# Moving SBUF buffers of a two-layer decoder by 64, 128 or 160 bytes

## The chip, the cores and the metric

The kernel runs on one core of one Trainium2 chip. The metric is device time in microseconds of one execution, as the median of several runs. A profile of one execution shows each engine's instructions: PE is the matmul engine (TensorE) and PEld its weight loads, DVE the VectorE, ACT the ScalarE, POOL the GpSimd, SP the SyncE that issues the DMAs.

## The reference

The reference runs two decoder layers on 256 tokens of width 1024, in float32.

```python
for l in range(DEPTH):                                  # two layers
    proj = x @ (a_w_in_first if l == 0 else b_w_in[l - N_A_LAYERS])
    # layer 0: 12-head recurrence with decay (rwkv7_time_mix); layer 1: stick-breaking attention
    mo = memory_attention(q_mem, mem, mem_kv[l])        # 4 heads over 256 memory tokens
    mix = jnp.concatenate([tok, mo], axis=-1) @ w_o[l]
    x = layer_norm(DEEPNORM_ALPHA * x + mix, ln[l, 0], ln[l, 1])
    if l % 2 == 0:
        ff = swiglu(x, ffn_gate_up[l // 2], ffn_down[l // 2])      # dense, width 2816
    else:
        ff = moe_swiglu(x, router[l // 2], exp_gate_up[l // 2], exp_down[l // 2])   # top 2 of 8
    x = layer_norm(DEEPNORM_ALPHA * x + ff, ln[l, 2], ln[l, 3])
    if l == N_A_LAYERS - 1:
        kv = x @ w_kv_shared                            # keys and values of layer 1
```

`swiglu(x, wgu, wd)` is `(silu(gate) * up) @ wd` with `gate, up = split(x @ wgu)`.

## The kernel before

Each weight product is written as three float32r matmuls. Both operands are split into a high part and the rest: `product` (L746) issues high x high, high x low and low x high into one PSUM bank. A matmul call is `mm(out, stationary, moving)` (L743, so L744 is the line of nearly every matmul in the profile); each one loads its stationary operand (128 columns of 512 bytes per partition) and streams the moving one (256 or 512 columns) past it. In the profile's names the moving operand stands first: `bank<-exp_w_hi,gathered_hi` streams `exp_w_hi` past the stationary `gathered_hi`.

The work goes through these stages in order:

- *Slabs.* 33 weight matrices of 1024 x 256 columns ("slabs"): four for the memory's keys and values, the rest for the input projections, the output projections and the shared keys and values. A slab is 48 matmuls of 256 columns (8 row blocks k, 2 halves, 3 products). The weights lie in two rings of pieces, `w_hi` and `w_lo`. The other operand is `mem_hi`/`mem_lo` for the first four slabs and `operand_hi`/`operand_lo` (`TH`, `TL`) for all others. In some slabs the operand is stationary and the weights are moving, in others it is the reverse (argument `channels` of `a_slab`, L769). Memory slabs 0 and 2 stream `mem`, 1 and 3 hold it stationary.
- *Dense feed-forward.* 22 steps. Each has 48 matmuls of 256 columns with `TH`/`TL` stationary and the gate and up weights moving, two transposes of the hidden block, and 12 matmuls of 512 columns with `ffn_ht_hi`/`ffn_ht_lo` stationary and the down weights moving.
- *Experts.* 8 passes, one for each expert, of 11 steps. A pass gathers the chosen tokens' rows (`DI` picks them out of `TH` and `TL`) into `gathered_hi`/`gathered_lo` (`XGH`, `XGL`). A step has 24 matmuls of 512 columns with `gathered` stationary and `exp_w_hi`/`exp_w_lo` moving (gate and up), two transposes, and 12 matmuls of 512 columns with `exp_ht_hi`/`exp_ht_lo` stationary and again `exp_w` moving (down). The scatter back streams `out_hi`/`out_lo` past the stationary `dispatch_t`.

In all these stages SP brings raw weights by DMA into slots of `raw`, ACT copies a piece to its high part, DVE subtracts to get the low part, and PE uses both. Semaphores count pieces: SP waits until DVE has finished with a slot, ACT until PE has used a ring place, PE until DVE has written the low part. Each engine's program is written out in order.

Between the first slabs and the dense part lies the recurrence of layer 0, a chain of small matmuls with ACT, DVE and POOL work between them; between layer 1's slabs lies the stick-breaking attention.

SBUF addresses are given out by hand. `Region` (L128) hands out buffers one behind the other, each rounded up to 32 bytes; `main` starts at the first free byte of a partition, which is byte 16512 = 129 x 128 in this program. Buffers of different stages share addresses: `Region(free_at, limit)` (L219, L266, L278) and `Region(mk_at, limit)` (L285) start where `main` ends or where `mem_keys` starts. From these calls the offsets of the buffers within a 128-byte line follow:

| buffer | before | after |
|---|---|---|
| `raw`, `w_hi`, `w_lo`, `exp_w_hi`, `exp_w_lo`, `exp_ht_hi`, `exp_ht_lo`, `x_tok` | 0 | 0 |
| `mem_hi`, `mem_lo` | 64 | 64 |
| `operand_hi`, `operand_lo` | 0 | 64 |
| `ident`, masks, `ln_rows`, `probs` (moved by 128 bytes) | 0 | 0 |
| `ones` (moved by 128 bytes) | 64 | 64 |
| `mem_keys`, `mem_values`, `q_mem` | 96 | 0 |
| `gathered_hi`, `gathered_lo`, `dispatch`, `dispatch_t`, `out_hi`, `out_lo` | 96 | 0 |
| `ffn_silu`, `ffn_h`, `ffn_ht_hi`, `ffn_ht_lo` | 96 | 0 |
| `softplus`, `weights_t`, `rhs`, `solved`, `level_times_inverse` | 96 | 0 |
| `decay_from`, `square`, `k_factor`, `rk` | 0 | 32 |

Within a buffer, the 128-column cuts of an operand and the 256- or 512-column cuts of the weights start at multiples of 512 bytes, so the offset in the table is that of every such operand.

Of the kernel before, what the change touches and what calls it, by code (L numbers as in the profile page):

```python
# [116 lines left out]
def program(nc, x, mem, a_w_in_first, a_mu_first, a_vec, a_w_up, a_a_up, a_g_up, a_r_k, b_w_in,  # L117
            w_kv_shared, mem_kv, w_o, ln, ffn_gate_up, ffn_down, router, exp_gate_up, exp_down, out):
    with ExitStack() as ctx:
# [3 lines left out]
        base = nc.sbuf_base  # L123
        end = nc.sbuf_usable_end
        ctx.enter_context(nc.sbuf_tensor("arena", [P, (end - base) // 4 - 16], F32))
        base = (base + 31) // 32 * 32

        class Region:  # L128


            def __init__(self, at, limit):
                self.at, self.limit = at, limit

            def __call__(self, name, shape, dt=F32):
                n = 4
                for s in shape[1:]:
                    n *= s
                t = nc.alloc_sbuf_tensor_at(name, shape, dt, offset=self.at)
                self.at += (n + 31) // 32 * 32
                assert self.at <= self.limit, (name, self.at - self.limit)  # L140
                return t


        main = Region(base, end - 64)
# [3 lines left out]

        X = main("x_tok", [P, NT, D])
        th_at = main.at  # L150
        TH = main("operand_hi", [P, KT, T], F32R)
        TL = main("operand_lo", [P, KT, T], F32R)
        gb_at = main.at
        GB = main("ln_rows", [P, 2, D])
        ID = main("ident", [P, P])
# [26 lines left out]
        BM = main("mid", [P, 2, TILES, NT])  # L182
        WM = main("w_mid", [P, TILES])
        SC = main("state_scale", [P, TILES])
        mk_at = main.at
        MK = main("mem_keys", [P, 2, 2, T])
        MVA = main("mem_values", [P, 2, NT, T])
# [373 lines left out]
        def w_o_bank(a):  # L561
            return bank[3 if a == 17 else a % 2]
# [3 lines left out]
        def y_of(g):  # L566

            at = HD * 4 * (g % 3)
            return Y[:, g // 3, at:at + 4 * HD]
# [52 lines left out]

        XH = TH[:, :, :].rearrange("p k t -> p (k t)")
        XL = TL[:, :, :].rearrange("p k t -> p (k t)")

# [116 lines left out]
        def _(pe):  # L742
# [3 lines left out]
            def product(out, lh, ll, rh, rl, start, stop):  # L746


                mm(out, lh, rh, start, False)
                mm(out, lh, rl, False, False)  # L750
                return mm(out, ll, rh, False, stop)
# [17 lines left out]
            def a_slab(a, channels, oh, ol, before=None):  # L769

                s = slabs[A_IDX[a]]
                if a >= 2:

                    if A_KIND[a - 2] != "dve":
                        pe.wait_ge(a_act, A_ACT[a - 2])
                    if A_KIND[a - 2] != "act":
                        pe.wait_ge(a_dve, A_DVE[a - 2])
                for pc in range(2):
                    q = s.first + pc
                    pe.wait_ge(lo_done, q + 1)  # L780
                    wh = WH[:, q % PIECES, :].rearrange("p (k c) -> p k c", k=4)
                    wl = WL[:, q % PIECES, :].rearrange("p (k c) -> p k c", k=4)
                    for kk in range(4):
                        k = 4 * pc + kk
                        if before:
                            before(k)
                        for m in range(2):
                            o = bank[a % 2][:, T * m:T * m + T]
                            cut = slice(P * m, P * m + P)
                            first = k == 0 and m == 0  # L790
                            if channels:
                                last = product(o, wh[:, kk, cut], wl[:, kk, cut], oh[:, k, :], ol[:, k, :],
                                               first, k == KT - 1)
                            else:
                                last = product(o, oh[:, k, cut], ol[:, k, cut], wh[:, kk, :], wl[:, kk, :],
                                               first, k == KT - 1)
                    last.then_inc(piece_used, 1)

            def columns_split(name):

                def before(k):
                    if k % 2 == 0:
                        wait_emptied(pe, name, k // 2)
                return before
# [84 lines left out]
            for a in range(4, 16):  # L889
                if a < 15:  # L890
                    a_slab(a, True, TH, TL, columns_split("tr1") if a == 4 else None)
                if 5 <= a <= 7:
# [213 lines left out]
            def joined(a, ks):  # L1106

                first = slabs[A_IDX[a]].first
                if a == 15:
                    wait_emptied(pe, "yt", 1)  # L1110
                elif a == 16:
                    wait_emptied(pe, "yt", 0)
                else:
                    wait_emptied(pe, "yt", 3)
                for k in ks:
                    cat_made(k)
                    pe.wait_ge(lo_done, first + k // 4 + 1)
                    wh = WH[:, (first + k // 4) % PIECES, :].rearrange("p (k c) -> p k c", k=4)
                    wl = WL[:, (first + k // 4) % PIECES, :].rearrange("p (k c) -> p k c", k=4)
                    for m in range(NT):  # L1120
                        cut = slice(P * m, P * m + P)
                        last = product(w_o_bank(a)[:, T * m:T * m + T], TH[:, k, cut], TL[:, k, cut], wh[:, k % 4, :],
                                       wl[:, k % 4, :], k == (6 if a == 15 else 0) and m == 0, False)
                return last
# [68 lines left out]
            joined(17, (5,)).then_inc(piece_used, 1)  # L1193
            a_slab(18, False, TH, TL)

# [23 lines left out]
            for f in range(FT + 1):  # L1219
# [5 lines left out]
                for pc in range(2):  # L1225
                    if f < FT:
# [4 lines left out]
                        for kk in range(4):  # L1231
# [3 lines left out]
                            for t in range(NT):  # L1235
                                cut = slice(P * t, P * t + P)
                                last = product(bank[f % 2][:, T * t:T * t + T], TH[:, k, cut], TL[:, k, cut],
                                               wh[:, kk, :], wl[:, kk, :], k == 0 and t == 0, k == KT - 1)
# [28 lines left out]
            for a in range(19, 29):  # L1267
                a_slab(a, a not in (23, 24, 25), TH, TL, columns_split("tr3") if a == 19 else None)
                if a == MEM1:
# [183 lines left out]
        def _(act):  # L1453
            def copy(out, in_):
                return nc.scalar.activation(out, in_, ACT.Copy)  # L1455
# [194 lines left out]
            def outputs(g):  # L1650
                act.wait_ge(sol_mm, SOL_N * g + 5)
                if g < 3:
                    if g == 0:
                        act.wait_ge(state_zero, 1)
                    for n in range(2):
                        i = 2 * g + n
                        for hd, rows in enumerate(HALVES):
                            nc.scalar.activation(S0[rows, i, hd, :], bank[6][rows, 4 * HD + HD * n:5 * HD + HD * n], ACT.Identity,
                                                 scale=SC[rows, i:i + 1])
                copy(y_of(g), bank[6][:, 0:4 * HD]).then_inc(sol_act, 1)  # L1660
# [231 lines left out]
        def _(dve):  # L1892
# [3 lines left out]
            def chain(ins):  # L1896
                chained[0] += 1
                return ins.then_inc(dve_chain, 1)

            def settle():  # L1900

                dve.wait_ge(dve_chain, chained[0])
# [79 lines left out]
            def chunks(t):  # L1982
                return t.rearrange("p (c t) -> p c t", c=NT)

            def products(i):
# [8 lines left out]
                chain(v.tensor_tensor(chunks(BT[:, i, :]), chunks(BT[:, i, :]), AR[:, i, :, 0, :], ALU.mult))  # L1994
                chain(v.tensor_tensor(SC[:, i:i + 1], EW[:, i % 2, 0, P:P + 1], WM[:, i:i + 1], ALU.mult))
                settle()
# [672 lines left out]
```

## Time and profile before

| | us |
|---|---|
| median of 3 runs (1446.46 to 1446.95) | 1446.64 |
| profiled execution | 1446.53 |
| its span, first to last instruction | 1444.8 |
| PE busy | 1403.4 |
| DVE busy | 1074.4 |
| ACT busy | 858.6 |

The profiled execution lasted 1.7 us longer than the span of its instructions, which lies around them. A matmul's busy time and mean duration include the depth of the engine's pipeline: consecutive matmuls overlap, and their ends are modelled. What a matmul costs in a stream of them is the distance from its start to the next one's start, which the timeline shows. The granted clock of the PE is given as a share of full speed: 1.00 is 2.4 GHz.

### The profile page before, as it was taken

The page shows a single profiled execution, that of the slowest core. Times are in us where ns is not written, and L with a number is a line of the kernel's source. Part 1 is how long each engine was busy: PE and PEld are TensorE (multiplying, and loading weights), DVE is VectorE, ACT ScalarE, POOL GpSimd, SP SyncE. Part 2 cuts the span into 40 slices and gives each one's busy share as a digit, 9 for nine tenths or more (in the row PEclk, how much of TensorE's full clock was granted, in tenths as well). Part 3 has the DMA queues.
Part 4 walks back from the last instruction along what each step waited for, and adds up shares of the span by engine and source line. Part 5 has one row for each costly group of instructions (what it writes and reads, how often), then busy time and mean ns, then how long its engine had stood idle before and what let it go on. Part 6 is the DMA issues. An engine that isn't in the chain of part 4 may idle for free.

```text
span 1444.8 us, 22324 instructions
## 1 busy us (share of the span) xinstructions
PE 1403.4 (97%) x8327; PEld 1183.4 (82%) x8327; DVE 1074.4 (74%) x1233; ACT 858.6 (59%) x993; POOL 89.7 (6%) x126
## 2 busy tenths in 40 slices
PE   7999999999999999999999999999999999999995
PEld 7887788899998986878888888888888888888884
DVE  4477766655555643488888888898898888888887
ACT  4554444344443447257777777777767777777772
POOL 1353021000000003000000000000000000000000
PEclk9999999999999999999999999999999999999998
DMA  9430025765543420659899999999999999999991
GB/s 307 149 122 29 2 64 159 218 215 179 175 132 117 163 71 0 226 183 358 286 367 367 310 366 367 311 366 337 338 366 310 367 366 310 366 366 310 366 363 61
DMA packets 293712, 355.20 MB, mean 246 GB/s; under 512 B 7116, under 2 KB 266250, under 8 KB 293642
## 3 DMA queue, kind: packets, MB, share of 16 engines
q1 hardware_dynamic: 293642, 354.25, 73.4%
q8 instruction: 46, 0.75, 0.2%
q14 instruction: 24, 0.20, 0.0%
HBM read 353.17 MB, written 1.05 MB: 245 GB/s over the span
## 4 chain that ended last, share of the span: by engine, by line
PE 92%; DVE 5%; ACT 1%; issue 1%; DMA 0%; POOL 0%; SPq 0%; DVEq 0%
PE bank L744 90%; PE bank L1401 1%; PE bank L765 0%; DVE x_tok L2253 0%; DVE operand_lo L1917 0%; DVE bn L2235 0%; DVE inverse L2110 0%; DMA ln_rows<-in_mem 0%; DVE products L2107 0%; PE bank L1247 0%; DVE w_lo L1912 0%; PE bank L873 0%; DVE exp_w_lo L2340 0%; DVE x_tok L2258 0%; ACT operand_hi L1455 0%
## 5 line engine op out<-in xcount | busy, mean ns | idle before, releaser
L2340 DVE TENSOR_TENSOR exp_w_lo<-raw,exp_w_hi 128x2048 fp32r<-128x2048 f32 x264 | 599.8, 2289 | 74.2 <-ACT exp_w_hi L1455 73.0
L1455 ACT ACTIVATE exp_w_hi<-raw 128x2048 fp32r<-128x2048 f32 x264 | 498.7, 1911 | 18.9 <-PE bank L744 18.9
L744 PE MATMUL bank<-exp_w_hi,gathered_hi 128*128 128x512 f32 x704 | 286.8, 407 | 0.0
L744 PE MATMUL bank<-exp_w_lo,gathered_hi 128*128 128x512 f32 x704 | 279.0, 396 | 0.0
L744 PE MATMUL bank<-exp_w_hi,gathered_lo 128*128 128x512 f32 x704 | 278.5, 396 | 0.0
L1912 DVE TENSOR_TENSOR w_lo<-raw,w_hi 128x1024 fp32r<-128x1024 f32 x132 | 157.5, 1228 | 55.9 <-ACT w_hi L1455 55.5
L744 PEld LDWEIGHTS bank<-exp_w_hi,gathered_lo 128*128 128x128 f32 x704 | 132.6, 188 | 32.4
L744 PEld LDWEIGHTS bank<-exp_w_lo,gathered_hi 128*128 128x128 f32 x704 | 133.2, 189 | 28.2
L744 PEld LDWEIGHTS bank<-exp_w_hi,gathered_hi 128*128 128x128 f32 x704 | 132.8, 189 | 28.1
L744 PE MATMUL bank<-w_hi,operand_hi 128*128 128x256 f32 x528 | 152.0, 288 | 2.9 <-DVE x_tok L2228 1.6
L744 PE MATMUL bank<-w_lo,operand_hi 128*128 128x256 f32 x528 | 149.1, 282 | 0.0
L744 PE MATMUL bank<-w_hi,operand_lo 128*128 128x256 f32 x528 | 149.1, 282 | 0.0
L1455 ACT ACTIVATE w_hi<-raw 128x1024 fp32r<-128x1024 f32 x132 | 133.5, 1054 | 24.1 <-PE bank L744 22.8
L744 PE MATMUL bank<-exp_w_hi,exp_ht_hi 128*128 128x512 f32 x352 | 137.6, 391 | 0.9 <-DVE exp_ht_lo L1917 0.9
L744 PE MATMUL bank<-exp_w_hi,exp_ht_lo 128*128 128x512 f32 x352 | 137.5, 391 | 0.0
L744 PE MATMUL bank<-exp_w_lo,exp_ht_hi 128*128 128x512 f32 x352 | 137.0, 389 | 0.0
L1455 ACT ACTIVATE exp_ht_hi<-bank 128x256 fp32r<-128x256 f32 x88 | 33.8, 385 | 121.4 <-PE bank L1401 121.4
L744 PEld LDWEIGHTS bank<-w_hi,operand_hi 128*128 128x128 f32 x528 | 100.7, 191 | 6.4 <-DVE x_tok L2228 1.8
L744 PEld LDWEIGHTS bank<-w_lo,operand_hi 128*128 128x128 f32 x528 | 100.9, 191 | 0.9
L744 PEld LDWEIGHTS bank<-w_hi,operand_lo 128*128 128x128 f32 x528 | 100.8, 191 | 0.0
L744 PE MATMUL bank<-operand_hi,w_hi 128*128 128x256 f32 x288 | 83.8, 291 | 0.2 <-DVE operand_lo L1917 0.2
L744 PE MATMUL bank<-operand_hi,w_lo 128*128 128x256 f32 x288 | 82.2, 285 | 0.0
(344 smaller groups left out, 1952.8 us busy)
## 6 DMA issues: line engine op xcount, KB each, us to landing
raw<-in_exp_gate_up SPq DMA_DIRECT2D x176, 1024.0 KB, 9.4
raw<-in_exp_down SPq DMA_DIRECT2D x88, 1024.0 KB, 11.5
raw<-in_ffn_gate_up SPq DMA_DIRECT2D x44, 512.0 KB, 5.3
raw<-in_a_w_in_first SPq DMA_DIRECT2D x11, 1024.0 KB, 5.4
raw<-in_ffn_down SPq DMA_DIRECT2D x22, 512.0 KB, 6.2
raw<-in_w_o SPq DMA_DIRECT2D x8, 1024.0 KB, 5.1
raw<-in_w_kv_shared SPq DMA_DIRECT2D x6, 1024.0 KB, 4.9
raw<-in_mem_kv SPq DMA_DIRECT2D x4, 1024.0 KB, 10.3
```

Of the source, the lines that this page charges most:

```text
L744: return nc.tensor.matmul(out, lhsT, rhs, start=start, stop=stop, skip_group_check=True)
L1401: last = nc.tensor.transpose(bank[4 + 3 * ((j - 1) % 2)][:, P * q:P * q + P], EH[:, P * q:P * q + P], ID[:, :])
L1455: return nc.scalar.activation(out, in_, ACT.Copy)
L1912: v.tensor_tensor(WL[:, q % PIECES, :], RAW[:, at:at + PIECE], WH[:, q % PIECES, :].bitcast(F32), ALU.subtract).then_inc(lo_done, 1)
L2340: v.tensor_tensor(MWL[:, RING_AT[r], :], RAW[:, at:at + MPIECE], MWH[:, RING_AT[r], :].bitcast(F32), ALU.subtract).then_inc(lo_done, 1)
```

## The change

The change moves buffers and nothing else: every engine has the same instructions in the same order, with other addresses. `at_line(n)` moves a region's next address up to n bytes behind a 128-byte line. It is called three times: ahead of `operand_hi` with 64, behind `operand_lo` with 0, and behind the small tables (ahead of `mem_keys`) with 0. The new rounding of `base` leaves it at 16512, which is on a line already. `levels` and `inverse0`, `inverse1`, which share the operand's place in the recurrence, keep their addresses (their region starts at `th_at`).

```diff
--- before.py
+++ after.py
@@ -123,13 +123,16 @@
         base = nc.sbuf_base
         end = nc.sbuf_usable_end
         ctx.enter_context(nc.sbuf_tensor("arena", [P, (end - base) // 4 - 16], F32))
-        base = (base + 31) // 32 * 32
+        base = (base + 127) // 128 * 128
 
         class Region:
 
 
             def __init__(self, at, limit):
                 self.at, self.limit = at, limit
+
+            def at_line(self, bytes_in=0):
+                self.at += (bytes_in - self.at) % 128
 
             def __call__(self, name, shape, dt=F32):
                 n = 4
@@ -148,8 +151,10 @@
 
         X = main("x_tok", [P, NT, D])
         th_at = main.at
+        main.at_line(64)
         TH = main("operand_hi", [P, KT, T], F32R)
         TL = main("operand_lo", [P, KT, T], F32R)
+        main.at_line()
         gb_at = main.at
         GB = main("ln_rows", [P, 2, D])
         ID = main("ident", [P, P])
@@ -182,6 +187,7 @@
         BM = main("mid", [P, 2, TILES, NT])
         WM = main("w_mid", [P, TILES])
         SC = main("state_scale", [P, TILES])
+        main.at_line()
         mk_at = main.at
         MK = main("mem_keys", [P, 2, 2, T])
         MVA = main("mem_values", [P, 2, NT, T])
```

## Rows read from the trace of the kernel before

**Rows 1.** The page: span, busy time, chain of waits.
```profile
span 1444.8 us, 22324 instructions
...
PE 1403.4 (97%) x8327; PEld 1183.4 (82%) x8327; DVE 1074.4 (74%) x1233; ACT 858.6 (59%) x993; POOL 89.7 (6%) x126
...
PE 92%; DVE 5%; ACT 1%; issue 1%; DMA 0%; POOL 0%; SPq 0%; DVEq 0%
```

**Rows 2.** Groups by shape on PE: xcount | busy us, mean ns; moving before stationary.
```profile
L744 PE MATMUL bank<-exp_w_hi,gathered_hi 128*128 128x512 f32 x704 | 286.8, 407 | 0.0
L744 PE MATMUL bank<-exp_w_lo,gathered_hi 128*128 128x512 f32 x704 | 279.0, 396 | 0.0
L744 PE MATMUL bank<-exp_w_hi,gathered_lo 128*128 128x512 f32 x704 | 278.5, 396 | 0.0
L744 PE MATMUL bank<-w_hi,operand_hi 128*128 128x256 f32 x528 | 152.0, 288 | 2.9 <-DVE x_tok L2228 1.6 <-DVE operand_lo L1917 0.9 <-DVE y_norm_chan L2143 0.3
...
L744 PE MATMUL bank<-exp_w_hi,exp_ht_hi 128*128 128x512 f32 x352 | 137.6, 391 | 0.9 <-DVE exp_ht_lo L1917 0.9
...
L744 PE MATMUL bank<-exp_w_lo,exp_ht_hi 128*128 128x512 f32 x352 | 137.0, 389 | 0.0
L744 PE MATMUL bank<-operand_hi,w_hi 128*128 128x256 f32 x288 | 83.8, 291 | 0.2 <-DVE operand_lo L1917 0.2
...
L744 PE MATMUL bank<-w_hi,ffn_ht_hi 128*128 128x512 f32 x88 | 34.8, 396 | 0.9 <-DVE ffn_ht_lo L1917 0.9
...
L744 PE MATMUL bank<-out_hi,dispatch_t 128*128 128x512 f32 x36 | 14.3, 397 | 0.4 <-DVE out_lo L2411 0.3
...
L744 PE MATMUL bank<-w_hi,mem_hi 128*128 128x256 f32 x32 | 8.9, 279 | 0.0
```

**Rows 3.** Timeline of PE, an expert: start us, duration us, instruction.
```profile
884.58 0.39 PE L744 MATMUL bank<-exp_w_lo,gathered_hi 128*128 128x512 f32 x1
...
886.91 0.39 PE L744 MATMUL bank<-exp_w_hi,gathered_lo 128*128 128x512 f32 x1
...
887.37 0.39 PE L744 MATMUL bank<-exp_w_lo,exp_ht_hi 128*128 128x512 f32 x1
...
889.63 0.40 PE L744 MATMUL bank<-exp_w_hi,exp_ht_lo 128*128 128x512 f32 x1
```

**Rows 4.** Timeline of PE, dense feed-forward.
```profile
384.10 0.40 PE L744 MATMUL bank<-w_lo,ffn_ht_hi 128*128 128x512 f32 x1
...
386.44 0.40 PE L744 MATMUL bank<-w_hi,ffn_ht_lo 128*128 128x512 f32 x1
...
387.86 0.28 PE L744 MATMUL bank<-w_lo,operand_hi 128*128 128x256 f32 x1
...
389.30 0.28 PE L744 MATMUL bank<-w_lo,operand_hi 128*128 128x256 f32 x1
```

**Rows 5.** Timeline of PE, first and last matmuls of memory slabs.
```profile
22.13 0.28 PE L744 MATMUL bank<-w_hi,mem_hi 128*128 128x256 f32 x1
...
27.79 0.28 PE L744 MATMUL bank<-mem_hi,w_hi 128*128 128x256 f32 x1
...
33.44 0.28 PE L744 MATMUL bank<-w_hi,mem_hi 128*128 128x256 f32 x1
...
38.78 0.28 PE L744 MATMUL bank<-w_hi,mem_lo 128*128 128x256 f32 x1
```

**Rows 6.** Timeline of PE, router logits.
```profile
613.00 0.28 PE L744 MATMUL bank<-operand_hi,router_hi 128*8 128x256 f32 x1
...
614.02 0.28 PE L744 MATMUL bank<-operand_hi,router_hi 128*8 128x256 f32 x1
```

**Rows 7.** Windows, expert stage: length, busy (count) by engine, PEclk, DMA share, GB/s.
```profile
628.00:1432.00 804.00, 802.30 (x3685) 654.44 (x3684) 702.49 (x565) 572.42 (x493) 10.87 (x16) 1.00 0.98 335
940.00:1000.00 60.00, 60.00 (x268) 48.66 (x267) 53.97 (x39) 43.36 (x36) 1.37 (x2) 1.00 1.08 367
```

**Rows 8.** Waits of ACT, expert stage: us in total, times, longest.
```profile
ACT exp_w_hi L1455 <- PE bank L744: 18.9, 24, 1.5
```

## The prediction

> **What bounds the kernel now.** I read the page first. PE is busy 1403.4 of 1444.8 us and the chain that ended last is 92% PE [rows 1], so the kernel is a stream of matmuls, and the time of one matmul in a stream times their number is nearly all of it. In the expert stage, 804 us long, PE is busy 802.3 us at a granted clock of 1.00 [rows 7]; it waits for nobody there. So the next view is the groups by shape on PE, which tell how many matmuls hold which buffers and how long one takes [rows 2], and then the timeline, since only the distance from start to start is the cost of one in a stream [rows 3 to 6]. The change touches no instruction. It can act only through where an operand starts within a 128-byte line, and the kernel before holds the same shapes at several offsets: a comparison made within one trace.
>
> **512 columns.** In an expert's step the gate-up matmuls have a stationary operand (`gathered`) at byte 96 of a line, the down matmuls one (`exp_ht`) at byte 0; shape, clock, moving ring and neighbours in time are the same. From 884.58 to 886.91 lie ten distances: 2.33 us, 233 ns each. From 887.37 to 889.63 lie ten: 2.26 us, 226 ns each [rows 3]. In the dense part the down matmuls have `ffn_ht` at 96, and ten distances from 384.10 to 386.44 are 2.34 us, 234 ns [rows 4]. There the job is that of `exp_ht`, and the figure is that of `gathered`. So it is the offset and not the job that costs about 7 ns. The groups' means say the same more coarsely: 396 ns for `gathered` and `ffn_ht`, 389 to 391 for `exp_ht` [rows 2].
>
> The change puts both on byte 0. `gathered` has three groups of 704, 2112 matmuls. At 7 ns that is 14.8 us; at the 5 ns between 396 and 391 it is 10.6 us. I take 6.5 ns, since the matmuls beside transposes need not gain all of it: 2112 x 6.5 = 13.7 us. `ffn_ht` has three products of 88 each [rows 2], 264 matmuls; at 7 ns, 1.8 us. The scatter, 36 of `out_hi` at 397 ns [rows 2] and as many of `out_lo`, goes from 96 and 96 to 0 and 0; at 6 ns, 0.4 us.
>
> **256 columns.** The slabs and the dense gate-up have `operand` at byte 0 and the weights at 0. From 387.86 to 389.30 lie twelve distances, 1.44 us, 120 ns each [rows 4]. The memory slabs are the same code with `mem` at byte 64, which is where `operand` goes. The slab from 22.13 to 27.79 has 48 distances, 5.66 us, 118 ns; the next, with the roles exchanged, 5.65 us to 33.44, 118 ns; the last, 47 distances to 38.78, 5.34 us, 114 ns [rows 5]. The first of them is left out, since it begins with waits. So byte 64 gives 118 or 114. The router's matmuls, with the same 256 moving columns of `operand` at byte 0 but only 8 stationary ones to load, come every 113 ns (nine from 613.00 to 614.02) [rows 6]: 113 is what the moving operand needs by itself, and the excess at 120 comes from reading a wide stationary operand beside it. At byte 64 that excess is sometimes gone and sometimes a third gone. Why one slab is at 114 and two at 118 the trace does not tell; I take the mean of the three slabs, (117.9 + 117.7 + 113.6) / 3 = 116.4, that is 3.6 ns gained, and keep 0 and 6.5 as ends.
>
> Three groups of 528 and three of 288 [rows 2] are 2448 matmuls: 2448 x 3.6 = 8.8 us (ends 0 and 15.9). Of these, 528 are in the 11 slabs ahead of the recurrence, where POOL and DVE work is also awaited; I count half of their 1.9 us as lost: 7.8 us.
>
> **What costs or changes nothing.** The rounding of the base moves nothing. The gather streams 128 columns of `dispatch`, 256 matmuls in all (8 passes of 32), whose both operands move; at 3 ns either way it is under 1 us. `decay_from`, `square`, `k_factor` and `rk` go from byte 0 to 32; they are read by POOL and DVE a dozen times each, so that even 20 ns apiece would be 1 us, partly beside PE's work. I count these at 0, with plus or minus 1 us. That a faster PE finds its weights ready is likely: the expert stage moves 335 GB/s on the mean, while where the DMA runs without a break it moves 367 [rows 7], so transfers alone would need 804 x 335 / 367 = 734 us, and the predicted stage, about 790, leaves 56 us. ACT's splits wait for PE to free a ring place, 18.9 us in all, and for no DMA [rows 8]; DVE is busy 702 of 804 us [rows 7], 89% of 790.
>
> Sum: 13.7 + 1.8 + 0.4 + 7.8 = 23.7 us off the profiled 1446.53 (span 1444.8 and 1.7 around it), which is 0.1 below the median shown. That is 1422.8, or 1423.
>
> **A rule that speaks against it.** Rows 2 to 5 show matmuls of one shape that differ by 5 to 7 ns with their operands' offsets. The Trainium skill (TensorE: Matmul & The Clock Gate, Part 2: What happens when you issue a matmul) says that PE has two independent SBUF read ports, one for the streaming operand and one for the weight load. The Trainium skill (SBUF — State Buffer, Specifications (TRN2)) gives lines of 16 bytes, of which 0, 64 and 96 are all multiples. By these two the offsets would not matter and the sum would be 0, which is the time of rival 3; the traced distances of 226 and 234 ns do not agree.
>
> **The rivals.**
> 1. *Byte 64 always gives the 114 of the last memory slab.* Then the 256-column part is 15.9 less 1.7 = 14.2, and with 14.8 for `gathered` the sum is 31: 1415. For it: the router's 113 is the floor, so 114 is possible. Against: two slabs of three.
> 2. *The expert stage is soon bound by its transfers.* Where the DMA runs without a break it is at 367 GB/s while PE, busy 60 of 60 us, keeps pace with it [rows 7]; if what it falls behind is not made good at the ends of the passes, the 13.7 and the 0.4 are lost, and the sum is 9.6: 1437. Also here: byte 64 gives nothing, which leaves 1431. Against: the 56 us of room.
> 3. *Nothing changes*, because `exp_ht` owes its 226 ns to its place behind the gate-up run and not to byte 0, and the memory slabs owe theirs to the quiet engines around them. Then 1446.5. Against: `ffn_ht`, in the same place, is at 234.
> 4. *Slower.* Two operands both on byte 0 cost 256 columns 7 ns over the 113 [rows 4, 6]. If the gate-up matmuls fall into that pattern, at twice the columns twice the 7, each would take 226 + 14 = 240 ns, 6 to 7 more than now: 2112 x 6.5 = 13.7 us and 1.8 of `ffn_ht` lost, against 7.8 gained: 7.7 us, 1454. It decides where the distance at 0 and 0 is above 234 ns; `exp_ht` at 226 is the evidence against it.
>
> **How the numbers follow.** The forecast, with byte 64 between 114 and 118 and the 512-column gain whole, has 0.58; rival 1, 0.18; rival 2, 0.14; rival 3, 0.05; rival 4, 0.05. The predicted time is the forecast's 1423. Its own range is 1417 to 1430 (10.6 or 14.8 for `gathered`, 118 or 115 for byte 64, the small buffers). The range wanted takes in rival 1 and most of rival 2, 1411 to 1436, which leaves out some 0.16. What a measurement can tell from no change is 0.2%, 2.9 us: faster 0.9, same 0.05, slower 0.05.
>
> **What the profile after would show.** Distances of 226 to 228 ns for `gathered` and `ffn_ht`, and means of 389 to 391; 114 to 118 for `operand`, steady within a run. If `gathered` stays at 233, the offset was not the cause; if it drops and PE shows waits for `exp_w_lo`, rival 2 holds. If `operand` stays at 120, the memory slabs were no measure for it. The recurrence should take as long as before.

## The result, and the profile after

The changed kernel runs in 1436.55 us (median of 4 runs, 1434.59 to 1436.85), the kernel before in 1446.8 us (4 runs, 1446.46 to 1448.15). The ratio over all runs is 0.9925, with a 95% interval of 0.9907 to 0.9942. The gain is 10.3 us where 23.7 were forecast, and the time lies just above the range of 1411 to 1436.

The page of the profile after (the profiled execution took 1436.54 us) answers to [rows 1]: PE's busy time fell by 10.7 us and the span by 10.0, and PE is 92% of the chain as before.

```profile
span 1434.8 us, 22324 instructions
...
PE 1392.7 (97%) x8327; PEld 1174.9 (82%) x8327; DVE 1074.8 (75%) x1233; ACT 858.2 (60%) x993; POOL 89.8 (6%) x126
...
PE 92%; DVE 5%; ACT 1%; issue 1%; DMA 0%; POOL 0%; SPq 0%; DVEq 0%
```

The groups by shape on PE (line, operation, moving and stationary operand, xcount | busy us, mean ns of one) answer to [rows 2]. All lines of the kernel have moved down by six.

```profile
L750 PE MATMUL bank<-exp_w_hi,gathered_hi 128*128 128x512 f32 x704 | 286.4, 407 | 0.0
L750 PE MATMUL bank<-exp_w_lo,gathered_hi 128*128 128x512 f32 x704 | 278.2, 395 | 0.0
L750 PE MATMUL bank<-exp_w_hi,gathered_lo 128*128 128x512 f32 x704 | 277.9, 395 | 0.0
L750 PE MATMUL bank<-w_hi,operand_hi 128*128 128x256 f32 x528 | 149.1, 282 | 3.0 <-DVE x_tok L2234 1.6 <-DVE operand_lo L1923 0.9 <-DVE y_norm_chan L2149 0.3
...
L750 PE MATMUL bank<-exp_w_hi,exp_ht_hi 128*128 128x512 f32 x352 | 137.9, 392 | 0.9 <-DVE exp_ht_lo L1923 0.9
...
L750 PE MATMUL bank<-operand_hi,w_hi 128*128 128x256 f32 x288 | 83.0, 288 | 0.2 <-DVE operand_lo L1923 0.2
...
L750 PE MATMUL bank<-w_hi,ffn_ht_hi 128*128 128x512 f32 x88 | 34.9, 396 | 0.9 <-DVE ffn_ht_lo L1923 0.9
```

`gathered` went from 396 to 395 and `ffn_ht` stayed at 396, where 389 to 391 were forecast for both. `operand` stationary went from 288 to 282. The timeline of PE (start us, duration us) tells the distances. First an expert's step, which answers to [rows 3]:

```profile
877.43 0.39 PE L750 MATMUL bank<-exp_w_hi,exp_ht_hi 128*128 128x512 f32 x1
...
879.93 0.40 PE L750 MATMUL bank<-exp_w_hi,exp_ht_lo 128*128 128x512 f32 x1
880.16 0.40 PE L750 MATMUL bank<-exp_w_hi,gathered_hi 128*128 128x512 f32 x1
...
882.72 0.39 PE L750 MATMUL bank<-exp_w_hi,gathered_lo 128*128 128x512 f32 x1
```

Each pair lies eleven distances apart: `exp_ht` 2.50 us, 227 ns each, as before; `gathered` 2.56 us, 233 each, as before (the median over all of them is 232 where it was 234). Then the dense part, which answers to [rows 4]:

```profile
385.56 0.28 PE L750 MATMUL bank<-w_lo,operand_hi 128*128 128x256 f32 x1
...
387.03 0.28 PE L750 MATMUL bank<-w_hi,operand_lo 128*128 128x256 f32 x1
387.15 0.39 PE L750 MATMUL bank<-w_hi,ffn_ht_hi 128*128 128x512 f32 x1
...
389.71 0.40 PE L750 MATMUL bank<-w_hi,ffn_ht_lo 128*128 128x512 f32 x1
389.94 0.28 PE L750 MATMUL bank<-w_hi,operand_hi 128*128 128x256 f32 x1
...
391.99 0.28 PE L750 MATMUL bank<-w_hi,operand_hi 128*128 128x256 f32 x1
```

`ffn_ht` has eleven distances in 2.56 us, 233 each (234 before). `operand` in the run behind the transposes has 13 in 1.47 us, 113 each; behind a run of `ffn_ht` 18 in 2.05 us, 114 each. Before it was 120.

Summed over all matmuls by the distance to the next start, `operand` stationary or moving takes 11.1 us less than before, `gathered` 2.1 less, `ffn_ht` 0.15 less. Half of `gathered`'s 2.1 us lies in the first expert pass, where the clock was at half for 3.4 us (619.8 to 623.3) and not for 6.8 (627.2 to 634.1); in the seven other passes its distances fell from 437.1 to 436.1 us, 0.6 ns a matmul. Something else gave back 2.6 us. This table cuts both spans at the starts of the same matmuls (us; the column for e7 belongs to an experiment below):

| part, from the start of one matmul to that of another | before | after | e7 |
|---|---|---|---|
| up to the first `ffn_ht` (memory slabs, layer 0's first part) | 278.8 | 276.8 | 275.6 |
| first to last `w_hi,ffn_ht_hi` (dense part) | 181.4 | 176.0 | 176.0 |
| slabs between, up to the first `q_chan,k_chan` | 81.3 | 79.1 | 79.1 |
| stick-breaking, up to the last `weights_t,vk_tok` | 37.3 | 39.9 | 37.0 |
| slabs, router, gather, up to the first `gathered` | 49.5 | 47.9 | 47.9 |
| first expert pass | 102.7 | 101.6 | 100.7 |
| the next six passes | 600.6 | 599.9 | 593.2 |
| last pass to the end | 113.2 | 113.4 | 112.0 |

The stick-breaking stage lost its 2.6 us to the clock. The windows (from:to, length, PE busy with its count, granted clock, DMA share, GB/s) of before, the whole stage first, then 5 us across the point where the clock falls:

```profile
541.50:579.00 37.50, 34.91 (x168) 0.91 0.00 0
...
540.00:545.00 5.00, 2.39 (x19) 1.00 0.00 0
545.00:550.00 5.00, 4.82 (x14) 0.53 0.00 0
```

and of after:

```profile
532.00:572.00 40.00, 37.41 (x168) 0.83 0.00 0
...
529.50:534.50 5.00, 3.37 (x28) 1.00 0.00 0
534.50:539.50 5.00, 3.84 (x11) 0.50 0.00 0
```

In both PE begins to wait between small matmuls (2.39 and 3.37 us busy of 5) and the clock then goes to half, 1.2 GHz. It stayed there for 6.8 us before (545.3 to 552.1) and for 13.7 us after (534.5 to 548.2): 0.91 and 0.83 on the mean of the stage.

### The profile page after: what moved, and what is told of

Read it like the earlier page. It is cut to its first block, busy times and chain, and to the rows that moved or that the text cites. A ratio compares the mean times of both kernels' runs of the same rounds, so it can differ in the third digit from the quotient of the medians.

```text
span 1434.8 us, 22324 instructions
## 1 busy us (share of the span) xinstructions
PE 1392.7 (97%) x8327; PEld 1174.9 (82%) x8327; DVE 1074.8 (75%) x1233; ACT 858.2 (60%) x993; POOL 89.8 (6%) x126
## 4 chain that ended last, share of the span: by engine, by line
PE 92%; DVE 5%; ACT 1%; issue 1%; DMA 0%; POOL 0%; SPq 0%; DVEq 0%
PE bank L750 90%; PE bank L1407 1%; PE bank L771 0%; DMA ln_rows<-in_mem 0%; DVE x_tok L2259 0%; DVE operand_lo L1923 0%; DVE bn L2241 0%; DVE inverse L2116 0%; DVE products L2113 0%; PE bank L1253 0%; DVE w_lo L1918 0%; PE bank L879 0%; DVE exp_w_lo L2346 0%; DVE x_tok L2264 0%; ACT operand_hi L1461 0%
## 5 line engine op out<-in xcount | busy, mean ns | idle before, releaser
L750 PE MATMUL bank<-w_hi,operand_hi 128*128 128x256 f32 x528 | 149.1, 282 | 3.0 <-DVE x_tok L2234 1.6
L750 PE MATMUL bank<-w_lo,operand_hi 128*128 128x256 f32 x528 | 146.2, 277 | 0.0
L750 PE MATMUL bank<-w_hi,operand_lo 128*128 128x256 f32 x528 | 146.1, 277 | 0.0
```

Of the source, the lines that this page charges most:

```text
L750: return nc.tensor.matmul(out, lhsT, rhs, start=start, stop=stop, skip_group_check=True)
```

## The experiments

The table of places in front was counted within 128 bytes. Counted within 256, by the same calls, the rings `w_hi`, `w_lo`, `exp_w_hi`, `exp_w_lo` and also `exp_ht` lie at 128 (the first free byte is 129 x 128, an odd number of lines); `mem` lies at 192; `operand` was at 128 and is at 192 now; `gathered`, `ffn_ht` and the scatter's buffers were at 96 and are at 0 now. So `gathered` stands 128 bytes from where `exp_ht` stands, though both are on a line.

That gives the main theory (A): for 512 columns what counts is where the stationary operand starts within 256 bytes, seen from the moving one. Rivals: the place doesn't matter, and the job or the neighbours make the 7 ns; or the absolute place counts and not that relative to the weights. All experiments but the last two were one run each, against one run of the kernel before on the same chip (1445.44, 1445.57 or 1446.29 us). The five runs of e10 spread over 5.7 us, so the total of a single run settles little; the readings below go by the distances and stretches of the traces. The experiments use one helper beside `at_line`, which is the same with 256 in place of 128:

```diff
+            def at_256(self, bytes_in):
+                self.at += (bytes_in - self.at) % 256
```

### e1: the small region at 128 of 256 bytes

```diff
         SC = main("state_scale", [P, TILES])
-        main.at_line()
+        main.at_256(128)
         mk_at = main.at
```

> The kernel after, with every buffer behind the small tables moved up by another 128 bytes: gathered, ffn_ht, out and dispatch then lie at byte 128 of 256, where exp_ht and all weights lie already; in the kernel after they lie at byte 0 of 256. Theory A (what counts is the place of the stationary operand relative to the moving one within 256 bytes, not within 128): gathered and ffn_ht fall from 232 ns from start to start to the 227 ns of exp_ht; 2112 x 5 + 264 x 5 ns = 12 us less than the kernel after, about 1424.5. Theory B (exp_ht is faster since it lies near the weights, at 92 KB, and gathered and ffn_ht at 213 KB): no change, 232 ns, 1436.5. Theory C (it is the order of the work around exp_ht): no change either.

Measured: 1429.28 us (before 1445.44). Timeline of PE, expert and dense part:

```profile
876.31 0.39 PE L753 MATMUL bank<-exp_w_hi,exp_ht_hi 128*128 128x512 f32 x1
...
878.80 0.39 PE L753 MATMUL bank<-exp_w_hi,exp_ht_lo 128*128 128x512 f32 x1
879.03 0.39 PE L753 MATMUL bank<-exp_w_hi,gathered_hi 128*128 128x512 f32 x1
...
881.52 0.39 PE L753 MATMUL bank<-exp_w_hi,gathered_lo 128*128 128x512 f32 x1
...
387.39 0.40 PE L753 MATMUL bank<-w_hi,ffn_ht_hi 128*128 128x512 f32 x1
...
389.92 0.39 PE L753 MATMUL bank<-w_hi,ffn_ht_lo 128*128 128x512 f32 x1
390.14 0.28 PE L753 MATMUL bank<-w_hi,operand_hi 128*128 128x256 f32 x1
...
391.91 0.28 PE L753 MATMUL bank<-w_hi,operand_hi 128*128 128x256 f32 x1
```

`gathered` now takes 226 ns (eleven distances in 2.49 us), exactly as `exp_ht` in front of it. A pass takes 98.85 us against 99.99 in after. `ffn_ht` takes 230, on the median 231, 228 and 227 in its three products. But `operand` behind it is at 118 (15 distances in 1.77 us) where after had 114, so that the dense part takes 177.2 us against 176.0: the faster run of 512 columns made the run of 256 columns behind it slower. The total is 4.8 us above theory A's 1424.5: by its distances `gathered` takes 7.0 us less than in after, where 10.6 were expected, and `operand` 2.5 more. `gathered` lies as far from the weights as in after, so theory B falls, and the order of the work is the same, so theory C falls too.

### e2: the same region at 192

The edit is that of e1 with 192 in place of 128.

> The kernel after, with every buffer behind the small tables at byte 192 of 256, 64 behind the weights' place, as the operand of the slabs has it now. Theory A: what 64 bytes of distance did for 256 columns (120 to 113 ns) it does for 512 as well, or at least does not harm: gathered and ffn_ht between 227 and 230 ns, 1424 to 1432. Theories B and C: 232 ns, 1436.5.

Measured: 1439.45 us (before 1445.44). The timeline of PE in an expert:

```profile
881.06 0.40 PE L753 MATMUL bank<-exp_w_hi,gathered_hi 128*128 128x512 f32 x1
...
883.63 0.40 PE L753 MATMUL bank<-exp_w_hi,gathered_lo 128*128 128x512 f32 x1
```

Eleven distances in 2.57 us: `gathered` takes 234 ns, 64 bytes away from the weights' place (on the median 235, 235 and 233 in its three products); a pass takes 100.4 us. So what was expected of theory A here, 227 to 230 ns, missed: a distance of 64 bytes, which helps 256 columns, does not help 512.

### e3: only `exp_ht` moved, by 128 bytes

```diff
+        mh.at_256(0)
         EHH = mh("exp_ht_hi", [P, 2, MW], F32R)
```

> The kernel after, with exp_ht_hi and exp_ht_lo alone moved up by 128 bytes, from byte 128 of 256 (the weights' place) to byte 0 (the place of gathered in the kernel after). Theory A: exp_ht rises from 227 to 232 ns, 1056 x 5 ns = 5 us slower than the kernel after, about 1442. Theories B and C: exp_ht stays at 227 ns and the time at 1436.5.

Measured: 1439.62 us (before 1445.44). The timeline of PE in an expert:

```profile
877.55 0.39 PE L754 MATMUL bank<-exp_w_hi,exp_ht_hi 128*128 128x512 f32 x1
...
880.10 0.41 PE L754 MATMUL bank<-exp_w_hi,exp_ht_lo 128*128 128x512 f32 x1
```

Eleven distances in 2.55 us: 232 ns where it was 227. The job, the neighbours and the place within 128 bytes are those of before. So the place within 256 bytes makes the difference, and rival 3 of the prediction, which gave it to the place behind the gate-up run, falls.

### e4: only `operand` moved, the small region back at 96

The edit is that of e1 with 96 in place of 128.

> One part of the change alone: the operand of slabs and dense gate-up 64 bytes behind its old place, the buffers behind the small tables at byte 96 of 256 as in the kernel before. All theories: operand keeps the 113 to 118 ns of the kernel after, gathered and ffn_ht the 233 to 234 ns of the kernel before; by the groups of the two traces the operand is worth some 11 us and the rest some 2 us against some 2.6 us lost in stick-breaking attention and elsewhere, so about 1436.

Measured: 1438.62 us (before 1445.44). `operand` takes 113 to 118 ns, `gathered` and `ffn_ht` 234. The dense part takes 177.5 us. So 6.8 us of the gain are there with `operand` alone. The time is 2.6 us above the 1436 expected; the stick-breaking stage took 38.9 us, 1.6 more than in before, with 10.2 us at half clock.

### e5: only the experts' weights moved, by 128 bytes down to 0

```diff
-        mw = Region(base + 4 * MSLOTS * MSLOT + 8192, base + 4 * (SLOTS * SLOT + 2 * PIECES * PIECE))
+        mw = Region(base + 4 * MSLOTS * MSLOT + 8192 - 128, base + 4 * (SLOTS * SLOT + 2 * PIECES * PIECE))
```

> The kernel after, with the experts' split weights alone moved down by 128 bytes, from byte 128 of 256 to byte 0; gathered stays at 0, exp_ht at 128. Theory A1 (the place of the stationary operand relative to the moving one): the roles swap, gathered falls from 232 to 227 ns, exp_ht rises from 227 to 232; 2112 x 5 less 1056 x 5 ns = some 5 to 6 us less than the kernel after, about 1430. Theory A2 (byte 128 of 256 is a good place for a stationary operand wherever the moving one lies): gathered stays at 232, exp_ht at 227, 1435.

Measured: 1430.8 us (before 1445.57). The timeline of PE in an expert:

```profile
881.04 0.40 PE L750 MATMUL bank<-exp_w_hi,exp_ht_hi 128*128 128x512 f32 x1
...
883.60 0.40 PE L750 MATMUL bank<-exp_w_hi,exp_ht_lo 128*128 128x512 f32 x1
883.84 0.40 PE L750 MATMUL bank<-exp_w_hi,gathered_hi 128*128 128x512 f32 x1
...
886.36 0.39 PE L750 MATMUL bank<-exp_w_hi,gathered_lo 128*128 128x512 f32 x1
```

Neither stationary operand has moved, and the two have changed places: `exp_ht` takes 233 ns (2.56 us by eleven) and `gathered` 229 (2.52 by eleven; on the median 228, 227 and 231 in its three products). The place relative to the weights counts, not the absolute one. A third product at 231 keeps part of the gain away; why, no run tells. That the total came out near the expected 1430 is luck: by their distances `gathered` takes 6.7 us less than in after and `exp_ht` 5.4 more, and a pass only 0.2 less, while the stick-breaking stage, which the edit doesn't touch, took 35.8 us against 39.9, with 3.4 us at half clock against 13.7.

### e6: `operand` at 0, 64 and 160 of 256, the small region as in e1

```diff
-        main.at_line(64)
+        main.at_256(0)
         TH = main("operand_hi", [P, KT, T], F32R)
```

> As the first experiment (buffers behind the small tables at byte 128 of 256), with the operand of the slabs and the dense part at byte 0 of 256 instead of 192: 128 bytes from the place of the weights. If the pattern for 256 columns had a period of 128 bytes, this is the place of the kernel before and operand is back at 120 ns, 11 us slower than the first experiment, about 1440. If it has one of 256, it is a new place: anything between the 113 of the router's matmuls and 120, so 1428 to 1440; I expect about 116 and 1433.

> As the first experiment, with the operand of the slabs and the dense part at byte 64 of 256: 64 behind a 128-byte line as in the kernel after, but on the other side of the weights' place. If a period of 128 bytes rules, nothing changes: 113 to 118 ns and 1429. If one of 256 does, the times of the slabs may differ from it; 113 to 120 ns, 1429 to 1440.

> As the first experiment, with the operand of the slabs and the dense part at byte 160 of 256, 32 behind the weights' place. If the excess over 113 ns comes from both reads meeting in the same 64 bytes, 32 bytes don't part them: about 120 ns, 1440. If any distance will do, 113 to 118 ns, 1429.

Measured, against 1445.57 before: 1438.27 at 0, 1431.43 at 64, 1432.96 at 160. The timeline of PE with `operand` at 0, in the dense part:

```profile
385.99 0.29 PE L753 MATMUL bank<-w_hi,operand_hi 128*128 128x256 f32 x1
...
388.75 0.29 PE L753 MATMUL bank<-w_hi,operand_lo 128*128 128x256 f32 x1
```

23 distances in 2.76 us are 120 ns, as with `operand` at the weights' place. At 64 and 160, which is 64 bytes on the other side and 32 from the weights, the median in the dense part is 118. (With `operand` at 64 the small tables behind it lie 128 bytes further on as well.) So 256 columns go by another pattern than 512: in the dense part 0 and 128 bytes from the weights are equally bad, and what lies between is better.

### e7: e1 with `ffn_ht` at 0

```diff
-        ff = Region(free_at, limit)
+        ff = Region(free_at + 128, limit)
```

> The first experiment (buffers behind the small tables at byte 128 of 256), with ffn_silu, ffn_h and ffn_ht alone at byte 0 of 256, their place in the kernel after. In the first experiment the dense part took 177.2 us from its first to its last down matmul, in the kernel after 176.1, though the down matmuls were faster there: the 24 operand matmuls that follow a down run came every 118 ns, and in the kernel after every 113. Theory E (the pace of a run of 256-column matmuls, 113 or 118, is set by how the run is entered, and down matmuls at 226 ns lead into 118): ffn_ht is back at 232, the operand matmuls behind it at 113, the dense part at 176 us, the whole 1 us less than the first experiment, about 1428. Theory F (the buffers' own places set the pace of operand, or it falls by chance): the operand matmuls stay at 118, and the dense part takes some 1.4 us more than in the first experiment, 178.6, the whole 1431.

Measured: 1423.33 us (before 1446.29). The timeline of PE, dense part:

```profile
385.95 0.39 PE L753 MATMUL bank<-w_hi,ffn_ht_hi 128*128 128x512 f32 x1
...
388.50 0.40 PE L753 MATMUL bank<-w_hi,ffn_ht_lo 128*128 128x512 f32 x1
388.74 0.28 PE L753 MATMUL bank<-w_hi,operand_hi 128*128 128x256 f32 x1
...
391.36 0.28 PE L753 MATMUL bank<-w_hi,operand_lo 128*128 128x256 f32 x1
```

`ffn_ht` is back at 232 ns (2.55 us by eleven), and the 23 distances of `operand` behind it are 2.62 us, 114 each. The dense part takes 176.0 us as in after, 1.1 less than in e1. So e1's loss there does come from the run in front: 256 columns with the same operands at the same places run at 113 or at 118, and here the work in front of them decides. The other kernels with `operand` at 192 agree: behind a run of `ffn_ht` it is 118 in e8, where `ffn_ht` stands as in e1, and 113 in after, e2 to e5, e10 and e11, where it stands elsewhere. The total of e7 is 6.0 us below e1 and 4.7 below the expected 1428, and half of these 6.0 us are the clock and not the edit: the stick-breaking stage took 1.9 us less (6.8 us at half clock, in e1 10.2) and the first expert pass 1.1 less (3.4 at half, in e1 6.8).

### e8: e1 with six matmuls of constants in the third step of the stick-breaking stage

```diff
+                    if s == 2:
+                        kept_warm(bank[0], 6)
                     pe.wait_ge(stick_masked, h + 1)
```

`kept_warm` is a function of the kernel before: it multiplies constants into a bank that nobody reads then.

> The first experiment, with six more matmuls that nobody reads (384 columns of float32 into a free bank) on PE while it waits some 2 us for the first masked block of stick-breaking attention. In the kernels run so far the stretch from the first to the last suffix-sum matmul takes 30.1 us where the granted clock is at half for 3.4 us of it, 31.7 at 6.8, 33.3 at 10.2 and 34.2 at 13.6. Theory G (what stick-breaking lost in the kernel after is the clock): with the wait filled the clock stays at full speed for all or all but 3.4 us of the stage, which takes 29 to 30.5 us instead of 33.3; the whole 1426 to 1427. Theory H (it is the new places of softplus and weights_t): the stage stays near 33 us and the whole at 1429 to 1430.

Measured: 1426.59 us (before 1446.29). The window of the whole stage:

```profile
535.40:571.50 36.10, 35.41 (x179) 1.00 0.00 0
```

The clock stays at 1.00, and the stage takes 36.1 us against 38.9 in e1 (where the clock was at half for 10.2 us), 37.3 in before and 39.9 in after. The stage's length goes by the time at half clock wherever its buffers lie: 35.8 us at 3.4 (e5), 37.0 to 37.3 at 6.8 (before, e2, e7), 38.9 at 10.2 (e1, e4 and e6 at 64 and 160), 39.8 to 40.0 at 13.7 (after, e3, e9 and e6 at 0).

### e9: the small region at 128, `operand` at 128 as before

The edits are those of e1 and of e6 with 128.

> The other part by itself, at the place that the experiments point to: the operand of the slabs where it was in the kernel before, the buffers behind the small tables at byte 128 of 256. If the two parts add up, gathered at 227 ns and operand at 120: some 9 us off the expert stage and 1 off the dense part, about 1435 against 1445.5 before.

Measured: 1439.36 us (before 1446.29). The timeline of PE in an expert:

```profile
881.19 0.39 PE L753 MATMUL bank<-exp_w_hi,gathered_hi 128*128 128x512 f32 x1
...
883.68 0.39 PE L753 MATMUL bank<-exp_w_hi,gathered_lo 128*128 128x512 f32 x1
```

Since `operand` has not moved here, the small region lies 256 bytes lower than in e1, and `gathered` still takes 226 ns (2.49 us by eleven). So for 512 columns two places 128 bytes apart differ and two places 256 bytes apart don't: the pattern repeats at 256. A pass takes 98.8 us, as in e1, and `operand` 120 ns, as in before; the expectation of 1435 missed, since the stick-breaking stage took 40.0 us with 13.7 us at half clock, 2.7 more than in before, and the part up to the first `ffn_ht` 1.4 more.

### e10 and e11: the gains together, and the changed kernel with e8's matmuls

e10 has the edits of e1, e7 and e8. e11 is the changed kernel with e8's edit alone. Five rounds each on one chip, with nine runs of the kernel before.

> The three edits that gained, together: the small region at byte 128 of a 256-byte period (so gathered, operand and the scatter stand there, as the weights and exp_ht do; operand at 192), the dense feed-forward's region moved on by 128 bytes (ffn_ht at byte 0), and six matmuls of constants ahead of the third head of the stick-breaking stage. Theory of the place in 256 bytes, with the clock: the gains of e7 and of e8 add up. e7 was at 1423.3 with the clock at half for 6.8 us of the stick-breaking stage (31.4 us long); with no half-clocked stretch that stage was 28.8 us in e8, so 2.6 us less: 1420.7, between 1419 and 1423, some 1.8% under the kernel before. gathered 227 ns, ffn_ht 232, operand 113 behind the down runs, the stage 28.8 us. Rival, that the extra matmuls or the place of ffn_ht only shift where the clock falls: the time stays at e7's 1423 or above, and the half-clocked stretch shows up in another place.

> The changed kernel as it is, with the six matmuls of constants ahead of the third head of the stick-breaking stage. If the 2.6 us that the stage lost between before and after is the longer stretch at half the clock (13.6 us against 6.8), the stage falls from 34.3 to 28.8 us and the kernel from 1436.5 to 1431, with gathered still at 232 to 234 and operand at 113 to 118. If the stage lost it by the places of its buffers (all on lines now), it stays above 31.5 us at full clock, and the kernel at 1434 or above.

Measured: e10 1423.75 us (1420.72 to 1426.45), e11 1433.69 (1429.96 to 1434.05), before 1446.35 (1445.34 to 1449.19). The ratios over all runs are 0.9835 (0.9817 to 0.9854) and 0.9902 (0.9886 to 0.9918). The windows of the stick-breaking stage, of e11:

```profile
532.20:568.30 36.10, 35.41 (x179) 1.00 0.00 0
```

and of e10, with the stretch behind it up to the experts:

```profile
530.60:566.80 36.20, 35.51 (x180) 1.00 0.00 0
566.80:615.80 49.00, 45.21 (x314) 0.99 0.54 176
```

In e11 all buffers lie as in after, and the stage takes 36.1 us where after had 39.9: the loss was the clock, and not the buffers' places. The kernel e11 gained only 2.9 of the 5.5 that I expected. I had counted the stage from its first `softplus` matmul, behind the six added ones; from the first `q_chan,k_chan` it gains 3.8. The rest lies in the slabs behind the stage. In e10 and e11 they run at 118 ns, in after, e7 and e8 at 113. Timeline of PE, e10:

```profile
569.77 0.28 PE L753 MATMUL bank<-w_hi,operand_hi 128*128 128x256 f32 x1
...
590.50 0.28 PE L753 MATMUL bank<-w_hi,operand_lo 128*128 128x256 f32 x1
```

and e8, with the same instructions at the same places in this stretch:

```profile
572.95 0.28 PE L753 MATMUL bank<-w_lo,operand_hi 128*128 128x256 f32 x1
...
594.50 0.28 PE L753 MATMUL bank<-w_hi,operand_lo 128*128 128x256 f32 x1
```

176 distances in 20.73 us, 117.8 each, and 190 in 21.55 us, 113.4 each: a run keeps its pace through four slabs. Against e7 the stage of e10 is 0.9 us shorter, but the stretch behind it 1.2 longer and the first pass 1.0, with the clock at half for 6.8 us there (614.6 to 621.5) instead of 3.4. The six matmuls have not been shown to be worth anything on top of e7; e10 beats both kernels, and e7's one run of 1423.33 is as fast. The 1420.7 expected of e10 missed, and what its rival named is what the profile shows: the time stays at e7's, and the stretch at half clock is longer in another place.

## Why the prediction was wrong, point by point

- **What bounds the kernel: right.** The span follows PE's distances; PE's busy time fell by 10.7 us and the span by 10.0.
- **512 columns: the step that failed.** "The change puts both on byte 0" counted within 128 bytes, by the premise that the change "can act only through where an operand starts within a 128-byte line". That the offset and not the job makes the 7 ns was right (e1, e3, e5), but the pattern of 512 columns repeats at 256 bytes (e1, e3 and e9), and nothing in [rows 2 to 4] had shown that 128 is its period: no operand of before stood 128 bytes from the weights' place. `gathered` gave 2.1 us, half of it by the clock, and not 13.7, and `ffn_ht` 0.15, not 1.8. With `gathered` truly at `exp_ht`'s place, in e1, it gave 9.1 us by its distances: the 226 to 227 ns were forecast well, for another address, but the 6.5 ns a matmul were too many even there (9.1 us by 2112 are 4.3), since half of the runs stand behind transposes and gain less (11 distances of 237 ns in e1 and of 240 in e4, where `gathered` lies as in before).
- **256 columns: mechanism right, size too small.** Byte 64 gives 113 to 118 ns. The term was 7.8 us and measured 11.1 by the distances, 4.5 ns a matmul where 3.6 were taken. The mean of the three memory slabs, 116.4, was too high: cut into runs without a gap, and each judged by its second half, 1807 distances of `operand` in after stand at 113 and 507 at 118, those of the dense part all at 113. The recurrence takes, from the last slab in front of it to the first behind, 95.1 us in both kernels, as predicted (95.1 to 98.0 in the experiments).
- **A term that was missing.** The stick-breaking stage was at zero in the sum and lost 2.6 us by a clock at half for 13.7 us in place of 6.8. In the profiles of all kernels that leave this stage's code alone, the clock was at half there for 3.4 to 13.7 us, and the stage took 35.8 (e5) to 40.0 us (e9), so it spreads by as much as a term of the sum. Whether the change itself makes it longer, one profile of each can't tell.
- **Transfers and the other engines: right.** In e10, where an expert pass takes 98.8 us, PE waits for no transfer; its only waits in this window, 1.1 us in all, are for DVE's `exp_ht_lo` and `out_lo`, as in the expert stage of before (1.2):

```profile
628.00:1410.00 782.00, 779.85 (x3641) 1.00 0.99 339
```

- **The sum.** 11.1 for `operand`, 2.1 for `gathered`, some 0.2 for the rest of 512 columns, less 2.6 for the stick-breaking stage are 10.8 us, against 10.0 between the spans; the 0.8 us between them are not assigned. That the time came within 1 us of the range is luck: `operand` gave 3.3 us more than its term, which hides part of what 512 columns did not give.
- **Rival 1** (always 114) holds for `operand` in the dense part and in the four slabs behind the stick-breaking stage, but not in others (the slab that ends at 90.4 us is at 118); with `gathered` where it was put, its 1415 was out of reach. **Rival 2** (transfers) falls by the window just shown. **Rival 3** (nothing changes) has nearly the right amount for `gathered` by a wrong cause: e3 and e5 move one buffer each and move the pace. The Trainium skill (TensorE: Matmul & The Clock Gate, Part 2: What happens when you issue a matmul), with its two independent read ports, would have both moves cost nothing; they changed 227 into 232 ns, so the traces do not agree. **Rival 4** (byte 0 and byte 0 collide) is false for 512 columns: equal places are the best ones, 227; for 256 they and those 128 bytes apart are the worst, 120.
- **The test that I named was too strong.** "If `gathered` stays at 233, the offset was not the cause": it stayed at 232 to 233, and the offset was the cause.

Two questions stay open. Why 512 columns have their best place at equal bytes and 256 columns their worst, no run tells. Nor what puts a run of 256 columns at 113 or at 118: in the dense part it is the run in front of it (e1 against e7), but e8 and e10 differ behind the same instructions.

## What to carry to other kernels

Where one shape runs at two paces in one trace, compare the full addresses of both of its operands, and not their place in a line of assumed length: a period that the trace doesn't show is a bound of its own, with a gain of zero at its low end. The place that is good for one width can be the worst for another, so try each width by itself, on the chip, with one buffer moved at a time. And a stage whose clock falls to half is a term with a spread of some us, to be looked up in the trace before a gain of 10 us is judged.

## What the runs showed of the hardware that was not expected

| stationary start, seen from the moving operand's, within 256 bytes | 512 columns | 256 columns, dense part |
|---|---|---|
| the same | 226 to 227 ns (`gathered` in e1 and e9; `exp_ht` of before); 231 in one product each of `ffn_ht` in e1 and `gathered` in e5 | 120 ns (before, e9) |
| 128 away | 231 to 233 (after, e3, e5, e7) | 120 (e6 at 0) |
| 64 above | 233 to 235 (e2) | 113 or 118 (after, e4) |
| 64 below | not tried | 118 (e6 at 64) |
| 32 below | 234 (before) | not tried |
| 32 above | not tried | 118 (e6 at 160) |

The 5 to 8 ns are 2 to 6% of a stream of matmuls, by addresses alone. A run of 256 columns whose operand stands 64 bytes from the weights' place has two paces, 113 and 118; it settles on one of them near its start and keeps it for up to 190 distances.
